# A hybrid encoder layer on one core: token norms on GpSimd, casts ahead of z evictions, and an earlier router for the first prompt tile

## The chip, the cores and the metric

The kernel runs on one core of a Trainium2 chip. The core has five engines that each run their own program and meet by semaphores: TensorE (PE: matmuls, with PEld for its weight loads), VectorE (DVE), ScalarE (ACT), GpSimd (POOL) and SyncE (SP), and 16 DMA engines. The metric is the device time of one execution in microseconds (us), lower is better; the median of several runs counts. Traces come from one profiled execution.

## The reference

One layer of a streaming encoder in fp32 over 9 tiles of 128 tokens: 1024 prompt tokens (8 tiles) and 8 streams of 16 sample tokens (one tile).

```python
h = rmsnorm(x, norm_mix)
z = h @ w_in                                   # 1024 -> 2816
o_r = groupnorm(retention(q, k, v, state))     # 8 heads of 64, chunked, with a carried state
o_a = sliding_window_attention(qa, ka, va)     # 8 query heads, 2 key heads, sinks, cached keys
x = x + concat(silu(g) * o_r, o_a) @ w_out
h = rmsnorm(x, norm_ffn)
q = (h @ w_q)                                  # 8 heads x 2 sides x 128
s = q . keys                                   # 128 keys a side
s1, i1 = top_k(s[side 0], 16); s2, i2 = top_k(s[side 1], 16)
sc, sel = top_k(s1 + s2, 16); e = i1 * 128 + i2 at sel
x = x + sum over 8 x 16 choices of softmax(sc) * gelu(h . u[e]) * v[e]
y = rmsnorm(x, norm_final)
```

A token chooses 128 of 16384 experts. A choice of a tile is one gather of 128 rows of u and v, 1 MB.

## The kernel before

The sample tile is tile 0, the prompt tiles are 1 to 8. For each tile there is a *front* (the mixer: retention, attention, w_out; then the router that finds the 128 experts of each token) and then 128 *choices*: GpSimd issues a gather (L571) into a ring of 6 buffers (7 after tile 0), DVE forms the dot product with h (L1466), ACT the gelu and the weight (L1127, L1129), and the row of v is added either by PE through a diagonal matrix (L984) or by DVE (L1501). In tile 0 DVE adds nearly all choices, since PE is then busy with the in-projection.

Every engine's program is written by generators that yield the *slot* in which their next piece is due, and a function `run` merges them slot by slot. Slots 0 to 169 are the front of tile 0; from slot 170 on each slot holds one choice, so the front of tile j runs between the choices of tile j − 1. The tables AT_SAMPLE, AT_FIRST and AT_PROMPT give the slots of the front's pieces for tile 0, tile 1 and the others, AT_FIRST and AT_PROMPT counted from the first choice of the tile before. A slot is an order, not a time: an engine waits where a semaphore makes it wait, and all that stands behind on that engine waits with it.

The in-projection z = h @ w_in is cut into 54 groups of one tile by 512 columns (256 for the last slice): groups 0 to 5 for the sample tile, 6 to 11 for tile 1, 12 to 53 for tiles 2 to 8. Each group is two halves of four k-steps on PE (L735; a step is two records in the trace, as are other fp32 matmuls), due at the slots of Z_SLOTS, from slices of w_in of up to 2 MB that SyncE loads (L588). ACT evicts a group (L1030) with the token's norm as its scale; groups 6 to 53 go to one of two buffers, from which SyncE stores them to DRAM (L627), and an eviction waits for the store of two groups earlier. Later the front of a tile loads its z back. SyncE's queue also loads w_q for the router, in sides of 512 KB for tiles 0 and 1 (L683) and then all 8 MB into place, once z is done (L689). The in-projection of tile 1 shares the last slots of the sample tile's front.

The sums of squares of the tokens: ACT squares (L1009), DVE adds up the eight k-steps (L1179) and PE adds over the partitions by a matmul with ones (L719; for the sample tile L715). GpSimd multiplies the tokens with the gain (L537).

```python
                    yield (0, 44, 45, 46, 47, 51, 52, 55, 56)[u]        # ACT, token_squares
...
                    yield (0, 45, 46, 47, 48, 53, 53, 62, 62)[u]        # DVE, token_sums
...
                    yield (7, 53, 53, 56, 56, 56, 56, 67, 67)[u]        # PE, token_sums
```

In the router of a tile DVE takes the 16 best of each side and of the candidates; ACT repeats the chosen places 16 times by a cast to bf16 (L1112), forms the exponential (L1113) and repeats the ranks by a second cast (L1116); DVE picks the row numbers with them (L1431 to L1437, twice) and forms the gate (L1449), which releases the tile's gathers. L822 is the product of the sample's queries with the cached states, L831 the transposes after the softmax, L1062 their copies.

## Time and profile before

| | |
|---|---|
| median of 3 runs | 3320.1 us (3317.74 to 3323.08) |
| profiled execution | 3321.59 us, span 3319.9 us |
| busy share PE / PEld / DVE / ACT / POOL | 84% / 42% / 69% / 39% / 43% |
| DMA | 1324.34 MB, mean 399 GB/s |
| queue of the gathers | 1208.03 MB, 88.6% of 16 engines' span |
| chain that ended last, by engine | DMA 43%, PE 31%, DVE 10%, ACT 9%, issue 5% |

The span runs from the first to the last instruction of the profiled execution; 1.7 us lie around it. A DMA share is the mean busy share of the 16 DMA engines. In rows of windows the busy times stand in the order PE, PEld, DVE, ACT, POOL, and the number after them is TensorE's granted clock as a share of its upper level: 1.00 is 2.4 GHz, 0.50 is 1.2 GHz.

### The profile page before, as it was taken

The page shows a single profiled execution, that of the slowest core. Times are in us where ns is not written, and L with a number is a line of the kernel's source. Part 1 is how long each engine was busy: PE and PEld are TensorE (multiplying, and loading weights), DVE is VectorE, ACT ScalarE, POOL GpSimd, SP SyncE. Part 2 cuts the span into 40 slices and gives each one's busy share as a digit, 9 for nine tenths or more (in the row PEclk, how much of TensorE's full clock was granted, in tenths as well). Part 3 has the DMA queues.
Part 4 walks back from the last instruction along what each step waited for, and adds up shares of the span by engine and source line. Part 5 has one row for each costly group of instructions (what it writes and reads, how often), then busy time and mean ns, then how long its engine had stood idle before and what let it go on. Part 6 is the DMA issues. An engine that isn't in the chain of part 4 may idle for free.

```text
span 3319.9 us, 29837 instructions
## 1 busy us (share of the span) xinstructions
PE 2789.2 (84%) x8950; PEld 1401.9 (42%) x8950; DVE 2286.5 (69%) x5206; ACT 1294.7 (39%) x3794; POOL 1412.0 (43%) x1179
## 2 busy tenths in 40 slices
PE   8978999378978897889788978897889788977877
PEld 5744456134523452345234523452345234522222
DVE  2458879866876677668767876687668766875444
ACT  2225222244344434543454345434543454343333
POOL 1014434244534463346345634464446344643332
PEclk8889999599999999999999999999999999999999
DMA  9479999999999999999999999999999999999998
GB/s 362 158 287 398 375 420 420 362 405 416 421 418 393 411 420 420 407 412 421 419 398 417 421 414 407 412 421 415 406 412 421 410 398 415 421 418 422 421 422 343
DMA packets 190178, 1324.34 MB, mean 399 GB/s; under 512 B 22064, under 2 KB 24752, under 8 KB 37936
## 3 DMA queue, kind: packets, MB, share of 16 engines
q0 software_dynamic: 165888, 1208.03, 88.6%
q1 hardware_dynamic: 23696, 113.40, 8.7%
q8 instruction: 70, 1.15, 0.1%
q10 hardware_dynamic: 432, 1.01, 0.1%
q14 instruction: 92, 0.75, 0.1%
HBM read 1303.61 MB, written 19.66 MB: 399 GB/s over the span
## 4 chain that ended last, share of the span: by engine, by line
DMA 43%; PE 31%; DVE 10%; ACT 9%; issue 5%; POOL 1%; SPq 0%; ACTq 0%; DVEq 0%
DMA ring_sb<-uv,expert_sb 42%; PE psum L984 17%; PE psum L735 6%; DVE ring_sb L1466 5%; DVE y_sb L1501 3%; ACT diag_sb L1135 2%; PE psum L957 2%; ACT weight_sb L1129 2%; DMA z<-gain_final_sb 1%; ACT L1127 1%; ACT weight_sb L1127 1%; ACT front_sb L1055 1%; PE psum L914 1%; POOL ring_sb L571 1%; DMA pool_sb<-w_in 1%
## 5 line engine op out<-in xcount | busy, mean ns | idle before, releaser
L984 PE MATMUL psum<-ring_sb,diag_sb 128*128 128x512 f32 x3728 | 1842.0, 627 | 466.1 <-ACT diag_sb L1135 465.4
L571 POOL DMA_INDIRECT ring_sb<-uv,expert_sb x1152 | 1392.4, 1209 | 1815.9 <-PE psum L984 1329.0
L1466 DVE SCALAR_TENSOR_TENSOR ring_sb<-ring_sb,h_sb 128x1024 f32<-128x1024 f32 x1152 | 1408.1, 1223 | 802.4 <-DMA ring_sb<-uv,expert_sb 791.1
L984 PEld LDWEIGHTS psum<-ring_sb,diag_sb 128*128 128x128 f32 x3728 | 671.8, 196 | 1430.8 <-ACT diag_sb L1135 838.0
L1127 ACT ACTIVATE weight_sb<-weight_sb 128x1 f32<-128x1 f32 x1152 | 232.5, 202 | 1592.4 <-DVE ring_sb L1466 1591.4
L1135 ACT ACTIVATE diag_sb<-ident_sb,weight_sb 128x128 f32<-128x128 f32 x932 | 374.1, 401 | 77.0 <-PE psum L984 47.3
L1129 ACT ACTIVATE weight_sb<-weight_sb,gate_sb 128x1 f32<-128x1 f32 x1152 | 339.2, 294 | 37.4
L1501 DVE SCALAR_TENSOR_TENSOR y_sb<-ring_sb,weight_sb,y_sb 128x1024 f32<-128x1024 f32 x211 | 270.3, 1281 | 71.2 <-ACT weight_sb L1129 71.1
L735 PE MATMUL psum<-pool_sb 128*128 128x512 f32 (+1 forms) x672 | 282.6, 574 | 13.8 <-ACT gain_final_sb L1030 13.8
L957 PEld LDWEIGHTS psum<-front_sb,pool_sb 128*128 128x128 f32 x1952 | 248.8, 192 | 87.0 <-issue 85.7
L957 PE MATMUL psum<-front_sb,pool_sb 128*128 128x128 f32 x1952 | 251.6, 275 | 1.1 <-ACT front_sb L1090 1.1
L735 PEld LDWEIGHTS psum<-pool_sb 128*128 128x128 f32 x672 | 129.6, 198 | 137.8 <-issue 133.7
L914 PE MATMUL psum<-w_out_sb,front_sb 128*128 128x512 f32 x288 | 126.3, 595 | 6.0 <-ACT front_sb L1079 6.0
L1466 DVE DVE_READ_ACCUMULATOR ring_sb<-ring_sb,h_sb 128x1 f32 x1152 | 94.6, 82 | 0.0
L914 PEld LDWEIGHTS psum<-w_out_sb,front_sb 128*128 128x128 f32 x288 | 54.1, 190 | 77.3 <-issue 65.5
L1030 ACT ACTIVATE gain_final_sb<-psum,x_rstd_sb 128x512 f32<-128x512 f32 (+1 forms) x48 | 31.2, 649 | 125.7 <-PE psum L735 71.9
L1127 ACT ACT_TABLE_LOAD x48 | 61.6, 1283 | 0.9
L1348 DVE FIND_INDEX8 front_sb<-front_sb 128x8 uint32<-128x128 f32 (+1 forms) x216 | 56.8, 263 | 0.0
L1349 DVE MATCH_REPLACE8 front_sb<-front_sb 128x128 f32<-128x128 f32 (+1 forms) x216 | 54.7, 253 | 0.0
L1163 DVE COPY held_sb<-held_sb 128x1 f32<-128x1 f32 x270 | 40.3, 149 | 19.3 <-ACT front_sb L1096 18.2
L1361 DVE FIND_INDEX8 front_sb<-front_sb 128x8 uint32<-128x128 f32 (+1 forms) x216 | 52.8, 263 | 0.0
L957 PEld LDWEIGHTS psum<-front_sb,ring_sb 128*128 128x128 f32 x352 | 42.4, 192 | 8.1 <-issue 8.1
(176 smaller groups left out, 1586.1 us busy)
## 6 DMA issues: line engine op xcount, KB each, us to landing
pool_sb<-w_in SPq DMA_DIRECT2D x14, 2048.0 KB, 10.1
ring_sb<-uv,expert_sb POOLq DMA_INDIRECT x1152, 12.3
ring_sb<-w_q SPq DMA_DIRECT2D x22, 512.0 KB, 10.3
front_sb<-z SPq DMA_DIRECT2D x8, 1408.0 KB, 10.3
z<-gain_final_sb SPq DMA_DIRECT2D x40, 256.0 KB, 9.7
pool_sb<-w_q SPq DMA_DIRECT2D x4, 2048.0 KB, 21.8
pool_sb<-w_q SPq DMA_DIRECT2D x10, 512.0 KB, 9.1
x_sb<-x SPq DMA_DIRECT2D x9, 512.0 KB, 8.6
```

What stands on the lines that cost most here:

```text
L571: eng.indirect_dma_start(out=uv[SLOT[n]], out_offset=None, in_=dr["uv"], in_offset=bass.IndirectOffsetOnAxis(ap=expert[:, j % 2, k:k + 1], ...
L735: mm = eng.matmul(bank(g % 2)[:, 0:w], tokens[j][:, k, :], rows[:, k, :], start=(k == 0), stop=(k == KC - 1))
L914: mm = eng.matmul(bank(6 + n), catT[:, k, :], w_out[:, k, n * BANK:(n + 1) * BANK], start=(k == 0), stop=(k == KC - 1))
L957: mm = eng.matmul(out, rows[:, k, :], hT[:, k, :], start=(k == 0), stop=(k == KC - 1))
L984: mm = eng.matmul(bank(b + half), diag[d % DIAGS][:, :], uv[SLOT[n]][:, D + half * BANK:D + (half + 1) * BANK], start=first, stop=last)
L1127: eng.activation(weight[:, one], weight[:, one], ACT.Gelu_apprx_tanh).then_inc(gl_ready, 1)
L1129: eng.activation(weight[:, one], weight[:, one], ACT.Copy, scale=gate[:, j % 2, one]).then_inc(weight_ready, 1)
L1135: eng.activation(diag[d % DIAGS][:, :], ident[:, :], ACT.Copy, scale=weight[:, one])\
L1348: eng.max_index(where16[:, g, 0:8], best16[:, g, 0:8], values[:, g, :])
L1349: last = eng.match_replace(spare[:, g, 0:values.shape[2]], best16[:, g, 0:8], values[:, g, :], LOWEST)
L1466: eng.scalar_tensor_tensor(out=u, in0=u, scalar=1.0, in1=h[:, :], op0=ALU.mult, op1=ALU.mult, accum_out=weight[:, k:k + 1]).then_inc(dot_r ...
L1501: eng.scalar_tensor_tensor(out=y[:, :], in0=uv[SLOT[n]][:, D:2 * D], scalar=weight[:, k:k + 1], in1=(x if first else y)[:, :], op0=ALU.mul ...
```

## The change

- **Norm sums of the prompt tiles.** GpSimd squares the tokens, folds 1024 columns to 512, 256 and 128 and then multiplies with the gain; ACT's squares and DVE's reductions go. PE sums the eight folds at slot 130, with the square root on ACT at slot 135 and the reciprocal on DVE at slot 136.
- **Start.** The sample's tokens are loaded into x, and the first slice of w_in in two halves; PE does half of group 0 before the token sum.
- **Group 6.** Its first half moves from slot 67 to slot 56.
- **Loads.** w_out follows the keys at slot 44. A fifth buffer for slices of w_in, in the ring, takes the slice of group 8 at slot 86; the first gather waits for group 8 (z_psum of 9).
- **Sample states.** Four buffers for the masked values instead of two, and a new order of that work.
- **Router.** The candidates are formed and chosen in two halves of four heads. For the sample tile the first half comes before the last sides, and the casts are due at slot 151, before, at slots 154 and 156. Tile 1's front is loaded 3 slots later, its router's sides come every 2.5 slots instead of 3, and its gate is due at slot 115 instead of 124. z is still stored by SyncE in its order.

The lines of the functions move: in the changed kernel L735 is L767, L822 is L854, L831 is L863, L860 is L892, L1030 is L1057, L1112 to L1116 are L1139 to L1143.

```diff
@@ tables
-    load=1, rope=(6, 7, 8, 9), rota=10, qkT=11, qaT=11, qkT_copy=(13, 14), sc=14, sw1=15, scT=16, sw0=16, qTd=17,
...
-    ms=49, rstd=51, h=51, hT=51, hT_copy=52, q=52, q_per=3, wide=1, cand=109, sc16=110, sc_per=2, width=115, exp_gate=116,
-    rank=119, pick=((118, 119, 120), (121, 122, 123)), gate=124)
+    load=4, rope=(8, 9, 10, 11), rota=12, qkT=13, qaT=13, qkT_copy=(15, 16), sc=16, sw1=17, scT=18, sw0=18, qTd=19,
...
+    ms=48, rstd=50, h=50, hT=50, hT_copy=51, q=51, q_per=2.5, wide=1, cand=(100, 103), sc_per=2, width=106,
+    exp_gate=107, rank=110, pick=((109, 110, 111), (112, 113, 114)), gate=115)
...
-    width=151, exp_gate=154, rank=156, pick=((153, 154, 155), (157, 158, 159)), gate=162)
+    width=151, exp_gate=151, rank=151, pick=((153, 154, 155), (157, 158, 159)), gate=162)
...
-           + ((67, 144), (145, 146), (147, 148), (149, 150), (151, 152), (153, 154))
+           + ((56, 144), (145, 146), (147, 148), (149, 150), (151, 152), (153, 154))
...
-W_SLOT = (0, 1, 2, 3) + (0, 1) * 7
+W_SLOT = (0, 1, 2, 3) + (0, 1) * 2 + (4,) + (0, 1) * 4 + (0,)
@@ GpSimd
-                    eng.wait_ge(squared, u + 1)
-                    eng.tensor_tensor(tokens[u], tokens[u], spread(gainT[:, :], 2, P), ALU.mult).then_inc(tokens_ready, 1)
+                    eng.wait_ge(xT_loaded[u], 16)
+                    if u:
+
+                        t = tokens[u].rearrange("p k t -> p (k t)")
+                        eng.tensor_tensor(folded[:, :], t, t, ALU.mult).then_inc(pool_step, 1)
+                        for i, w in enumerate((512, 256)):
+                            eng.wait_ge(pool_step, 3 * (u - 1) + i + 1)
+                            eng.tensor_tensor(folded[:, 0:w], folded[:, 0:w], folded[:, w:2 * w], ALU.add).then_inc(pool_step, 1)
+                        eng.wait_ge(pool_step, 3 * u)
+                        eng.tensor_tensor(sums[u - 1], folded[:, 0:P], folded[:, P:2 * P], ALU.add).then_inc(reduced, 1)
+                        eng.wait_ge(reduced, u)
+                    eng.tensor_tensor(tokens[u], tokens[u] if u else staged, spread(gainT[:, :], 2, P), ALU.mult)\
+                       .then_inc(tokens_ready, 1)
...
                 if n == 0:
                     eng.wait_ge(state_stored, 16)
+                    eng.wait_ge(z_psum, 9)
@@ SyncE
-                    yield 0 if i < 4 else Z_SLOTS[Z_LAST_OF_LOAD[W_PRIOR[i]]][1] + 1
-                    if i >= 4:
+                    if W_SLOT[i] == 4:
+                        yield 86
+                        eng.wait_ge(oTa_psum, 1)
+                    else:
+                        yield 0 if i < 4 else Z_SLOTS[Z_LAST_OF_LOAD[W_PRIOR[i]]][1] + 1
...
+                    if i == 0:
+                        first = w // 2
+                        eng.dma_start(w_slots[0][:, 0:first], dr["w_in"][:, 0:first]).then_inc(w_first_half_loaded, 16)
...
-                yield 66
-                eng.wait_ge(reduced, TILES - 1)
+                eng.wait_ge(ss_psum, 1)
                 eng.dma_start(w_out[:, :, :], dr["w_out"]).then_inc(w_out_loaded, 16)
...
-                            yield slot_of(0) + 4 if side < 3 else at(1, "q") + 3 * (side - 3) + 3
+                            yield slot_of(0) + 4 if side < 3 else at(1, "q") + int(2.5 * (side - 3)) + 3
@@ PE
-                    yield (7, 53, 53, 56, 56, 56, 56, 67, 67)[u]
+                    yield 130 if u else 10
...
-                        mm = eng.matmul(bank(3)[:, u:u + 1], diag[u % 2][:, :], ones[:, :], start=True, stop=True)
+                        if u == 1:
+                            eng.wait_ge(S_ready, HEADS)
+                        mm = eng.matmul(bank(2)[:, u:u + 1], sums[u - 1], ones[:, :], start=True, stop=True)
@@ ACT
-            def token_squares():
-                for u in range(TILES):
-                    yield (0, 44, 45, 46, 47, 51, 52, 55, 56)[u]
...
+            def token_norms():
+                yield 0
+                eng.wait_ge(xT_loaded[0], 16)
+                eng.activation(squares, x[:, :], ACT.Square).then_inc(squared, 1)
+                for i in range(2):
+                    yield 135 if i else 10
@@ DVE
-            def token_sums():
-
-                for u in range(1, TILES):
-                    yield (0, 45, 46, 47, 48, 53, 53, 62, 62)[u]
...
+                for g in range(SLICES - 1):
+                    yield from best_of_side(g)
+                if j == 0:
+
+                    yield from best_of_head(0)
+                yield from best_of_side(SLICES - 1)
+                if j:
+                    yield from best_of_head(0)
+                yield from best_of_head(1)
```

How the rows move on two engines. The first place is PE in the sample tile's front, from the last score products of the cached keys to the transposes that follow the softmax. Before, with diag the reduced squares and y_sb the tokens of tile 1:

```order
L719 MATMUL psum<-ones_sb,diag1_sb 128x1 [waits reduced]
L719 MATMUL psum<-ones_sb,diag0_sb 128x1 [waits reduced]
L822 MATMUL psum<-front_sb,ring_sb 128x16 [waits sample_loaded,qTd_ready]
L822 MATMUL psum<-front_sb,ring_sb 128x16 x31
L831 MATMUL psum<-ident_sb,front_sb 128x128 [waits p_ready]
...
L719 MATMUL psum<-ones_sb,diag1_sb 128x1 [waits reduced]
L719 MATMUL psum<-ones_sb,diag0_sb 128x1 [waits reduced]
L735 MATMUL psum<-pool_sb,y_sb 128x512 [waits z_ready,tokens_ready,w_slice_loaded0]
L735 MATMUL psum<-pool_sb,y_sb 128x512 x3
L860 MATMUL psum<-ident_sb,ring_sb 128x128 [waits z_ready,oTr_ready,qTd_ready,pT_ready]
```

The same place of the changed kernel:

```order
L842 MATMUL psum<-kaT_sb,front_sb 128x128
L767 MATMUL psum<-pool_sb,y_sb 128x512 [waits z_ready,tokens_ready,w_slice_loaded0]
L767 MATMUL psum<-pool_sb,y_sb 128x512 x3
L854 MATMUL psum<-front_sb,ring_sb 128x16 [waits sample_loaded,qTd_ready]
L854 MATMUL psum<-front_sb,ring_sb 128x16 x31
L863 MATMUL psum<-ident_sb,front_sb 128x128 [waits p_ready]
...
L892 MATMUL psum<-ident_sb,ring_sb 128x128 [waits z_ready,oTr_ready,qTd_ready,pT_ready]
```

The sums L719 are gone from here, and the half group of z stands ahead of the product with the cached states instead of behind the transposes.

The second place is ACT at the end of the sample tile's router, where the evictions of z groups 6 to 11 (gain_final_sb) meet the casts. Before:

```order
L1030 ACTIVATE gain_final_sb<-psum,x_rstd_sb 128x512 x3
L1030 ACTIVATE gain_final_sb<-psum,x_rstd_sb 128x256
L1112 CAST front_sb<-front_sb 128x2048
L1113 ACT_TABLE_LOAD
L1113 ACTIVATE front_sb<-front_sb 128x128
L1030 ACTIVATE gain_final_sb<-psum,x_rstd_sb 128x512
L1116 CAST front_sb<-front_sb 128x2048
L1030 ACT_TABLE_LOAD
L1030 ACTIVATE gain_final_sb<-psum,x_rstd_sb 128x512
```

The same place of the changed kernel:

```order
L1057 ACTIVATE gain_final_sb<-psum,x_rstd_sb 128x512 x2
L1139 CAST front_sb<-front_sb 128x2048
L1140 ACT_TABLE_LOAD
L1140 ACTIVATE front_sb<-front_sb 128x128
L1143 CAST front_sb<-front_sb 128x2048
L1057 ACTIVATE gain_final_sb<-psum,x_rstd_sb 128x512
L1057 ACTIVATE gain_final_sb<-psum,x_rstd_sb 128x256
L1057 ACTIVATE gain_final_sb<-psum,x_rstd_sb 128x512
```

Both casts now stand behind two evictions, before behind four and five.

## Rows read from the trace of the kernel before

**Rows 1.** Windows: length, busy us per engine, granted clock, DMA share, GB/s.

```profile
60.00:140.00 80.00, 69.64 (x294) 50.65 (x293) 35.70 (x45) 18.84 (x35) 11.53 (x7) 0.74 0.40 150
140.00:218.00 78.00, 70.18 (x384) 50.21 (x384) 45.37 (x252) 14.43 (x19) 0.00 (x0) 0.98 0.66 237
218.00:590.00 372.00, 338.82 (x1119) 183.16 (x1120) 303.02 (x528) 120.70 (x322) 149.08 (x115) 0.96 0.99 404
600.00:620.00 20.00, 4.90 (x15) 3.67 (x13) 19.17 (x64) 8.26 (x18) 6.95 (x6) 0.59 0.82 275
1030.00:1360.00 330.00, 282.28 (x912) 140.05 (x911) 236.29 (x564) 140.05 (x422) 157.65 (x128) 0.97 1.00 411
```

**Rows 2.** Timeline of POOL: the first gather.

```profile
218.41 1.90 POOL L571 DMA_INDIRECT ring_sb<-uv,expert_sb  x1 [131.44 <-DVE gate_sb L1449]
```

**Rows 3.** Chain that ended last, from the start to 120 us: start, length, what.

```profile
11.41 26.80 PE psum L735 x64
...
84.44 13.68 PE psum L822 x64
...
102.09 3.54 PE psum L735 x8
```

**Rows 4.** Windows: the prompt tiles' norm sums and what follows.

```profile
62.20:98.00 35.80, 28.42 (x121) 24.37 (x119) 17.25 (x14) 10.67 (x23) 9.33 (x5) 0.50 0.56 193
```

**Rows 5.** Groups of PE instructions, 62.2 to 84.4 us.

```profile
L719 PE MATMUL psum<-ones_sb,diag_sb 128*128 128x1 f32 x12 | 3.2, 359 | 2.8 <-DVE diag_sb L1179 2.8
```

**Rows 6.** Timeline of PE from the start.

```profile
7.02 3.54 PE L715 MATMUL psum<-ones_sb,x_sb 128*128 128x1 f32 x16 [7.02 <-ACT x_sb L1009]
```

**Rows 7.** The chain again, later: one half group.

```profile
269.04 5.20 PE psum L735 x8
```

**Rows 8.** Timeline of ACT, 92 to 108 us.

```profile
101.65 1.93 ACT L1062 COPY front_sb<-psum 128x1024 f32<-128x1024 f32 x2 [8.42 <-PE psum L831]
```

**Rows 9.** Groups of POOL instructions, 0 to 100 us.

```profile
L537 POOL TENSOR_TENSOR pool_sb<-pool_sb,gainT_sb 128x1024 f32<-128x1024 f32 x7 | 13.1, 1896 | 15.4 <-ACT w_out_sb L1009 15.4
```

**Rows 10.** Timeline of DVE in the sample tile's front.

```profile
47.52 0.69 DVE L1246 TENSOR_TENSOR front_sb<-front_sb,mode_sb 128x512 f32<-128x512 f32 x1 [7.39 <-ACT kaT_sb L1045]
```

**Rows 11.** Timeline of DVE around the sample tile's choice of experts.

```profile
191.79 0.29 DVE L1405 TENSOR_TENSOR front_sb<-front_sb 128x128 f32<-128x128 f32 x1
...
193.39 0.29 DVE L1422 TENSOR_TENSOR front_sb<-front_sb 128x128 uint32<-128x128 uint32 x1
204.10 1.22 DVE L1431 TENSOR_TENSOR front_sb<-front_sb,starts_sb 128x2048 bf16<-128x2048 bf16 x1 [10.42 <-ACT front_sb L1112]
...
206.62 2.29 DVE L1437 TENSOR_REDUCE front_sb<-front_sb 128x128 f32<-128x2048 bf16 x1
...
217.84 0.28 DVE L1449 TENSOR_TENSOR gate_sb<-front_sb,esum_sb 128x128 f32<-128x128 f32 x1
```

**Rows 12.** Timeline of ACT at the same place.

```profile
201.81 0.47 ACT L1030 ACTIVATE gain_final_sb<-psum,x_rstd_sb 128x256 f32<-128x256 f32 x1 [7.38 <-DMA z<-gain_final_sb]
202.18 1.89 ACT L1112 CAST front_sb<-front_sb 128x2048 bf16<-128x2048 uint32 x1
204.09 1.28 ACT L1113 ACT_TABLE_LOAD   x1
205.38 0.31 ACT L1113 ACTIVATE front_sb<-front_sb 128x128 f32<-128x128 f32 x1
...
210.42 1.89 ACT L1116 CAST front_sb<-front_sb 128x2048 bf16<-128x2048 uint32 x1
```

**Rows 13.** Timeline of the SP queue ahead of it.

```profile
209.78 0.33 SPq L588 DMA_DIRECT2D pool_sb<-w_in  x1
```

**Rows 14.** Timeline of the SP queue at the end of tile 0's choices.

```profile
619.56 2.20 SPq L689 DMA_DIRECT2D pool_sb<-w_q  x4
```

**Rows 15.** Timeline of DVE: the gate of tile 1.

```profile
643.74 0.28 DVE L1449 TENSOR_TENSOR gate_sb<-front_sb,esum_sb 128x128 f32<-128x128 f32 x1
```

**Rows 16.** Waits in tile 0: total us, times, longest us.

```profile
ACT gain_final_sb L1030 <- DMA z<-gain_final_sb: 42.5, 7, 13.1
```

More of the change, by code:

```diff
@@ L316, in program @@
         oTa = turned[:, 512:1024]
+        vm += [t.rearrange("p (b e) -> p b e", b=STREAMS) for t in (oTr, oTa)]
         bmask = sb("bmask", [P, STREAMS])
@@ L350, in program @@
         tokens = [t[:, :].rearrange("p (k t) -> p k t", k=KC) for t in (h, y)] + tokens
-        squares = [x[:, :], w_out[:, 0, :]]
+        staged = x[:, :].rearrange("p (k t) -> p k t", k=KC)
+        squares = w_out[:, 0, :]
+        folded = gain_final
+        sums = [t[:, :] for t in diag] + [weight[:, :], gate[:, 0, :], gate[:, 1, :]] + [expert[:, i, :].bitcast(F32) for i in range(2)]
         z_out = [gain_final[:, i * 512:(i + 1) * 512] for i in range(2)]
@@ L419, in program @@
         w_q_loaded = sem("w_q_loaded")
-        w_slice_loaded = [sem(f"w_slice_loaded{i}") for i in range(4)]
+        w_slice_loaded = [sem(f"w_slice_loaded{i}") for i in range(5)]
+        w_first_half_loaded = sem("w_first_half_loaded")
         q_side_loaded = [sem(f"q_side_loaded{i}") for i in range(5)]
@@ L728, in in_projection @@
                         yield Z_SLOTS[g][half]
+                        if g == 0 and half == 0:
+                            eng.wait_ge(w_first_half_loaded, 16)
+                        elif half == 0 or g == 0:
+                            eng.wait_ge(w_slice_loaded[W_SLOT[i]], 16 * W_TIMES[i])
                         if half == 0:
-                            eng.wait_ge(w_slice_loaded[W_SLOT[i]], 16 * W_TIMES[i])
                             eng.wait_ge(tokens_ready, j + 1)
@@ L941, in router @@
                         for half in range(2):
-                            yield at(j, "q") + per * side + half
+                            yield at(j, "q") + int(per * side) + half
                             if side == 0 and half == 0:
@@ L1170, in token_norms @@
                     eng.reciprocal(x_rstd[:, some], x_std[:, some]).then_inc(x_rstd_ready, 1)
-            def token_sums():
-                for u in range(1, TILES):
-                    yield (0, 45, 46, 47, 48, 53, 53, 62, 62)[u]
-                    eng.wait_ge(squared, u + 1)
-                    if u >= 3:
-                        eng.wait_ge(ss_psum, u - 1)
-                    eng.tensor_reduce(diag[u % 2][:, :], squares[u % 2].rearrange("p (k t) -> p t k", k=KC), AX.X, ALU.add)\
-                       .then_inc(reduced, 1)
             def states():
-                todo = sorted([(AT_VALUES[hh], 1, hh) for hh in range(HEADS)] + [(AT_STATE_SUM[hh], 0, hh) for hh in range(HEADS)],
-                              key=lambda a: (a[2] + 2 * (1 - a[1]), a[1]))
-                for due, values, hh in todo:
+                for due, what, hh in AT_STATE_WORK:
                     q, r = hh // 2, hh % 2
@@ L1189, in states @@
                     yield due
-                    if values:
+                    if what == "values":
                         if hh == 0:
```

97 lines of the change are left out of this document (48 added, 49 removed).

## The prediction

> **What bounds the kernel now.** I read the windows first [rows 1]. From 1030 to 1360 us, one prompt tile, the DMA share is 1.00 at 411 GB/s, and DVE is busy 236 of 330 us, ACT 140, PE 282: the gathers set the time there, and the change's edit of those tiles (the candidate sums cut in two, four small DVE instructions more) lies beside a full DMA and costs nothing; if DVE were the bound it would cost about a microsecond a tile. The stretch from 218 to 590 us, the sample tile's choices with the third pass of the in-projection beside them, has a DMA share of 0.99, with PE busy 339 of 372 us: nearly two bounds at once. Before the first gather it is otherwise: the share is 0.40 from 60 to 140 us and 0.66 from 140 to 218 us, which is 48 and 26.5 us of DMA time unused. The first gather starts at 218.41 us, released by the gate on DVE [rows 2]. So the time is the front up to that gather, then bytes over a full DMA. What shortens the front shortens the kernel, as long as the bytes that the front did not move are not handed on, and the DMA stays full afterwards.
>
> In the front the chain of waits is PE's nearly all the way [rows 3]: the in-projection from 11.41 us, the cached-state product L822 from 84.44 us, a half group of z at 102.09 us. After the router's scores it is DVE and ACT.
>
> **The change part by part: the front.** I add up how much earlier the first gather starts.
>
> *Start.* Before, PE's first group waits until 11.41 us for its 2 MB slice [rows 3], and the token sum L715 (3.54 us) runs ahead of it from 7.02 us [rows 6]. After, half a slice is enough. Scaled tokens bound the start: GpSimd's scaling takes 1.90 us [rows 9] and can start about a microsecond before 7.02 us, since it no longer waits for ACT's square; so PE starts near 8.0 us, 3.4 us earlier. But the token sum then stands between the two halves, on the path, and takes back up to its 3.54 us. I take +0.5 (−0.1 to +3.4).
>
> *Norm sums.* From 62.2 to 98 us PE is busy 28.42 of 35.80 us [rows 4], so it idles 7.4 us, all of it before L822 starts at 84.44; and the 12 records of L719 there take 3.2 us [rows 5]. After, these sums come at slot 130 and DVE's reductions are gone, so 10.6 us leave the path. GpSimd's part: per tile a square and a scaling at the 1.90 us of its one known product [rows 9], and adds over 512, 256 and 128 columns, by columns 0.95, 0.47 and 0.24 us: 5.5 us a tile as an estimate, 44 us for eight, from about 43 us on. Only the first tile is wanted early, by the half group that moves to slot 56, at about 72 us. If a fold took twice as long it would still be done by 55 us.
>
> *The half group moved ahead of L822.* It costs there 3.5 us (8 records at 102.09, after a dense stretch [rows 3]) to 7 us (all of it at half clock); the one at 269.04 us, which follows waiting, took 5.20 [rows 7]: I take −5.2. Its old place falls free: L831 ends at 101.65, where ACT's two copies start that the next product waits for (1.93 us, the first of them 0.97 [rows 8]), so that product starts at 102.6 instead of 105.63: +3.0. The granted clock of 62.2 to 98 us is 0.50, the 1.2 GHz level [rows 4], and L822's 13.68 us lie wholly in it. A half group of 8 records in 5.20 us instead of 3.54 is one in which the clock rose on the way; with such a dense piece right ahead of it, L822 may run in part at 2.4 GHz, where it would take 6.8. I take 9.0: +4.7 (0 to +6.8). Together with the norm sums 10.6 − 5.2 + 3.0 + 4.7 = +13.1 (6.6 to 18.9).
>
> *What lies beside it.* Four buffers for the masked values, a second square-root table load (1.28 us by [rows 12]) in the group norm that was shared before, the first head's candidates in DVE's wait ahead of the last sides, and the eight sums on PE inside the router: gains and losses of 0.5 to 1.8 us that I cannot tell apart; 0 (−2 to +2). The folds of GpSimd run beside DVE. DVE's reductions over one input ran beside GpSimd's products before without showing it; for an instruction with two SBUF inputs, such as L1246 at 47.52 us, 0.69 us [rows 10], the trace has no such meeting. Were each of the three on the path there held for one GpSimd instruction, that would be 3 × 1.90 = 5.7 us, which is half of the norm sums' gain; I take 0 and put it into the lower bound. The Trainium skill says this would happen: by "SBUF — State Buffer", section "Who interferes with whom", a DVE instruction with two SBUF inputs and a GpSimd instruction that reads SBUF exclude one another for the whole instruction. By that rule the sum is up to 5.7 us smaller; no row here shows it or denies it.
>
> *Casts.* Candidates are chosen at 192.08, the end of L1405 [rows 11]. The cast L1112 that repeats them starts only at 202.18, behind z evictions, one of which waited 7.38 us for a z store; the second cast L1116 starts at 210.42, behind another eviction [rows 12]; the gate is done at 218.12 [rows 11]. After, both casts stand behind the evictions of the z groups g6 and g7 alone, the first two of the four that stood ahead: cast 1.89 from 192.08 to 193.97, table load and exponential 1.6, second cast done at 197.5. DVE's first pick takes 4.8 us (204.10 to 208.91), from 193.97 to 198.8, the second the same to 203.6, then the sums and the gate 1.0 (the second cast's end at 212.31 and 4.8 give 217.1; the gate ends at 218.12): 204.6 instead of 218.12, +13.5. It falls to 8 if g7's eviction comes 5 us after the candidates.
>
> Sum: 0.5 + 13.1 + 0 + 13.5 = 27.1. The first gather starts near 191.3 us (bounds 184 to 200). Its new wait for nine z groups asks for g8, which PE ends before the gate, since its weights now have a slot of their own; behind the waiting gather stand all others.
>
> **Part by part: what is handed on.** *Deferred bytes.* Before, the load of 2 MB at 209.78 stands 8.6 us ahead of the first gather [rows 13], after, it goes with the gathers, and so does a z store of 256 KB: 2.3 MB at 411 GB/s is 5.6 us; −6 (−3 to −9). *First prompt tile at slot 115.* Between 600 and 620 us DVE is busy 19.17 of 20 us, with the router of tile 1 between the choices, and the DMA share is 0.82 [rows 1]: DVE is the bound. The 8 MB of w_q go out at 619.56 us [rows 14] and fill the DMA under the rest of that work, up to the gate at 644.02 [rows 15]. After, the router's work stands nine slots earlier and w_q's load still at the end of z: the 24.5 us that it covered have a share of 0.82 too, which loses 24.5 × 0.18 = 4.4 us; −4 (−10, if the denser sides hold z up on PE as well, to +6, if a gate nine slots ahead of tile 1's first gather ends a stall there).
>
> Net 27.1 − 6 − 4 = 17 us. The profiled execution takes 3321.6 us (span 3319.9 and 1.7 around it), 1.5 over the median of 3320.1, so 3304.5 for it and **3303 us** as a median.
>
> **The rivals.** Anything under 0.2%, 6.6 us, is not to be told from no change.
>
> *A. The clock stays at 1.2 GHz ahead of L822, and DVE meets the folds.* Speaks for it: the front's 0.50 [rows 4]. The front gains 27 − 4.7 − 2 (the half group at 7) − 4 = 16; net 6 to 8, 3313.
>
> *B. The clock stays up from the half group on, and w_q is covered as before.* Front +2 by L822 at 6.8, +2 by the half group, +3 at the start, nothing lost at tile 0's end, deferral 3: 34 − 3 = 31, so 3289.
>
> *C. The change moves the gather and not the end.* The bytes are the same, and PE is 91% busy from 218 to 590 us [rows 1]: if the third pass of z on PE, and not the gathers, sets when w_q can be loaded, an earlier gather only lengthens that stretch. For it: the two bounds are close. Against it: the DMA is at 0.99 there, so PE's slack is used. It gives 3320.
>
> *D. Slower: z evictions block ACT.* In tile 0's choices ACT waits 42.5 us in 7 waits for z stores [rows 16], with the weighing of choices queued behind the eviction, and the buffers behind that. SyncE stores z in its order, and w_q's sides, now every 2.5 slots instead of 3, stand between the stores with waits of their own. Today the ring covers it (DMA 0.99). If these waits doubled, the extra 42 us less 17 would be 3345; it decides once they add more than 17 us, at a total near 60. Against it: the sides add no instruction to that queue, they stand closer.
>
> **How the numbers follow.** Main case 0.55, A 0.17, B 0.13, C 0.10, D 0.05. The main case's own range is 3296 to 3310. Faster by over 6.6 us: main, B and two thirds of A, with the little that C leaves: 0.82. The same: the rest of A and most of C, 0.12. Slower 0.06. The range 3286 to 3315 takes in B and A and leaves C and D out.
>
> **What would show it.** The first gather between 184 and 200 us; L767 with y_sb directly ahead of L854, with L854's 64 records in 7 to 13.7 us by the granted clock; DVE free of reductions from 50 to 95 us; L1139 right behind the candidates and a gate 12 to 13 us later; GpSimd products of 5.5 us a tile from about 43 us. Wrong would be a gather that waits for z_psum, DVE instructions near 48 and 85 us that got longer, a DMA share under 0.9 from 520 to 640 us, or ACT waits for z stores well over 42.5 us.

## The result, and the profile after

The changed kernel is slower: 3331.7 us in the median of 17 runs (3321.7 to 3339.4), the kernel before 3322.4 us (17 runs, 3317.6 to 3326.7); the ratio is 1.0033, with a 95% interval of 1.0025 to 1.0041. The forecast was 3303 us, and so a faster kernel. The profiled execution of the changed kernel is one of its quick ones: 3325.8 us, span 3324.1.

In this profile the first gather did come as forecast. The timeline of POOL of the changed kernel (start, length, what; it answers to [rows 2]) and the chain of waits around the place of [rows 3]:

```profile
195.62 1.90 POOL L590 DMA_INDIRECT ring_sb<-uv,expert_sb  x1 [99.92 <-DVE gate_sb L1476]
```

```profile
9.43 6.39 PE psum L767 x8
15.81 1.68 PE psum L742 x16
17.49 20.73 PE psum L767 x56
...
75.33 5.85 PE psum L767 x8
81.17 8.43 PE psum L854 x64
89.60 3.51 PE psum L863 x16
```

195.6 instead of 218.4 us: the front is 22.8 us shorter. The start gives nothing here: PE begins at 9.43 instead of 11.41, the token sum (1.68) stands in between, and the 72 records of the first groups end at 38.22, 0.01 later than before. The half group and L854 took 5.85 and 8.43 us, where 5.2 and 9.0 were forecast. The transposed heads behind them, before and after:

```profile
105.63 0.22 PE psum L860 x2
```

```profile
94.20 0.49 PE psum L892 x2
```

At the end of the router the two casts and the gate, from the timelines of ACT and DVE (they answer to [rows 11, 12]):

```profile
182.70 1.90 ACT L1139 CAST front_sb<-front_sb 128x2048 bf16<-128x2048 uint32 x1 [4.24 <-DVE front_sb L1432]
184.62 1.28 ACT L1140 ACT_TABLE_LOAD   x1
185.91 0.31 ACT L1140 ACTIVATE front_sb<-front_sb 128x128 f32<-128x128 f32 x1
186.13 1.88 ACT L1143 CAST front_sb<-front_sb 128x2048 bf16<-128x2048 uint32 x1
```

```profile
195.04 0.28 DVE L1476 TENSOR_TENSOR gate_sb<-front_sb,esum_sb 128x128 f32<-128x128 f32 x1
```

The cast waits for DVE alone, and the gate is done 12.6 us after it starts; 12.5 had been worked out.

This is one execution. Eight of the kernels profiled below and here have the same front up to the first gather (after, e1, e5, e6, e7, e10, e12 and e13), and in their profiles it starts between 194.4 and 209.1 us, in five of the eight past 200; the median is 200.5, 18 us ahead of the kernel before. The difference lies ahead of the candidates: from their end to the end of the gate it is 12.7 us in each. Behind the transposes one and the same product takes 3.59 us in the profiles of after, e1, e10 and e13, where the granted clock from 100 to 120 us is 0.84 to 0.91 and the first gather starts by 200.1 us, and 6.84 us in those of e5, e6, e7 and e12, with a clock of 0.63 to 0.71 and a first gather from 200.8 us on. In the chains of after and of e12 (L912 there is L908):

```profile
97.09 3.59 PE psum L908 x32
```

```profile
99.56 6.84 PE psum L912 x32
```

A few us between the first gathers of two profiles are therefore not yet the work of an edit.

So the time is lost behind the first gather. Two windows of each kernel, up to its first gather and from there to the first gather of tile 1 (gather 128), in the columns of [rows 1]. Before:

```profile
0.00:218.40 218.40, 191.95 (x854) 131.44 (x854) 91.46 (x311) 47.34 (x72) 19.55 (x27) 0.89 0.65 248
218.40:660.90 442.50, 360.73 (x1159) 194.71 (x1160) 360.67 (x671) 138.30 (x370) 165.64 (x129) 0.89 0.98 398
```

After:

```profile
0.00:195.60 195.60, 179.97 (x838) 123.09 (x838) 78.25 (x307) 37.58 (x62) 54.50 (x59) 0.91 0.69 264
195.60:667.90 472.30, 372.98 (x1175) 200.27 (x1174) 358.30 (x674) 139.31 (x368) 164.24 (x129) 0.89 0.95 378
```

Tile 0's choices take 472.3 us instead of 442.5, 29.8 us longer, at a DMA share of 0.95 instead of 0.98. Unused DMA time (length times what the share lacks to 1; the shares are rounded, so each product is good to 1 to 2.5 us) falls by 15.8 us in the front (76.4 to 60.6) and grows by 14.7 in tile 0 (8.9 to 23.6). So the front's gain in unused time is given back; and the rate per unit of share is lower too, 398 instead of 406 GB/s (378/0.95 and 398/0.98), which over 472 us is some 9 us more. From gather 128 on the two kernels run alike: it comes 7.0 us later, and the last gather of all 4.3 us later (3298.7 against 3294.4).

Gathers are a ruler that both kernels share. The table has, for the profiled execution of each kernel, the start of gather 0 and the time between gathers 0, 64, 96 and 128, all read from the timeline of POOL; the ratio is to the kernel before, measured on the same chip. It holds the experiments too.

| kernel | median us | ratio, 95% interval | gather 0 | 0 to 64 | 64 to 96 | 96 to 128 |
|---|---|---|---|---|---|---|
| before | 3322.4 | 1 | 218.4 | 208.5 | 106.9 | 127.1 |
| after | 3331.7 | 1.0033 [1.0025, 1.0041] | 195.6 | 222.1 | 117.4 | 132.8 |
| e1_first_slots_back | 3308.1 | 0.9968 [0.9956, 0.9981] | 194.7 | 219.2 | 105.7 | 126.4 |
| e2_first_slots_alone | 3346.4 | 1.0077 [1.0064, 1.0090] | 223.6 | 214.8 | 117.9 | 130.8 |
| e3_casts_back | 3336.7 | 1.0042 [1.0027, 1.0056] | 213.8 | 213.8 | 117.8 | 131.2 |
| e4_z_stores_act | 3324.2 | 1.0007 [0.9996, 1.0018] | 209.5 | 217.4 | 114.1 | 134.0 |
| e5_late_gate | 3321.5 | 0.9991 [0.9979, 1.0003] | 203.0 | 222.0 | 117.9 | 120.7 |
| e6_stores_act | 3323.8 | 1.0008 [0.9999, 1.0016] | 202.7 | 219.2 | 112.7 | 134.0 |
| e7_slots_back_stores_act | 3313.6 | 0.9974 [0.9964, 0.9985] | 200.8 | 219.8 | 107.6 | 126.8 |
| e8_slots_back_half_back | 3308.6 | 0.9968 [0.9956, 0.9980] | 199.9 | 220.7 | 107.5 | 127.4 |
| e9_two_halves_early | 3320.0 | 0.9985 [0.9973, 0.9998] | 197.4 | 224.0 | 106.1 | 126.9 |
| e10_late_gate_sparse | 3315.9 | 0.9983 [0.9967, 0.9998] | 200.1 | 220.7 | 106.8 | 126.6 |
| e11_slots_back_casts_back | 3313.2 | 0.9965 [0.9955, 0.9976] | 209.0 | 209.5 | 106.6 | 128.2 |
| e12_wq_slice_early | 3331.4 | 1.0016 [1.0003, 1.0029] | 209.1 | 222.3 | 115.8 | 130.7 |
| e13_slots_back_wq_slice_early | 3316.4 | 0.9979 [0.9968, 0.9989] | 194.4 | 217.5 | 107.6 | 129.6 |

Medians of different chips differ by up to 4 us for the same kernel (before: 3319.8 to 3324.0), so kernels are compared by their ratios. 0.1% is 3.3 us.

### The profile page after: what moved, and what is told of

It reads as the page before. It is cut to its first block, busy times and chain, and to the rows that moved or that the text cites. A ratio compares the mean times of both kernels' runs of the same rounds, so it can differ in the third digit from the quotient of the medians.

```text
span 3324.1 us, 29878 instructions
## 1 busy us (share of the span) xinstructions
PE 2793.7 (84%) x8950; PEld 1400.8 (42%) x8950; DVE 2274.0 (68%) x5234; ACT 1287.8 (39%) x3786; POOL 1456.9 (44%) x1211
## 4 chain that ended last, share of the span: by engine, by line
DMA 43%; PE 31%; DVE 10%; ACT 9%; issue 5%; POOL 1%; SPq 0%; ACTq 0%; DVEq 0%
DMA ring_sb<-uv,expert_sb 40%; PE psum L1016 17%; PE psum L767 7%; DVE ring_sb L1493 5%; DVE y_sb L1528 3%; DMA z<-gain_final_sb 2%; ACT diag_sb L1162 2%; PE psum L989 2%; ACT weight_sb L1156 1%; ACT L1154 1%; ACT weight_sb L1154 1%; ACT front_sb L1082 1%; PE psum L946 1%; POOL ring_sb L590 1%; DMA ring_sb<-w_q 1%
## 5 line engine op out<-in xcount | busy, mean ns | idle before, releaser
L767 PE MATMUL psum<-pool_sb 128*128 128x512 f32 (+1 forms) x672 | 287.6, 583 | 23.8 <-ACT gain_final_sb L1057 23.8
L767 PEld LDWEIGHTS psum<-pool_sb 128*128 128x128 f32 x672 | 133.5, 204 | 151.9 <-issue 146.4
L1057 ACT ACTIVATE gain_final_sb<-psum,x_rstd_sb 128x512 f32<-128x512 f32 (+1 forms) x48 | 30.9, 646 | 98.5 <-DMA z<-gain_final_sb 54.9
## 6 DMA issues: line engine op xcount, KB each, us to landing
pool_sb<-w_in SPq DMA_DIRECT2D x12, 2048.0 KB, 10.9
```

Source lines behind the costliest of these rows:

```text
L767: mm = eng.matmul(bank(g % 2)[:, 0:w], tokens[j][:, k, :], rows[:, k, :], start=(k == 0), stop=(k == KC - 1))
```

## The experiments

### Is it tile 1's slots, or the stream of z?

Theory 1: the earlier and denser front of tile 1 costs the time. Theory 2: the stream of z groups through PE, ACT's eviction and SyncE's store sets the end of tile 0's choices, so that nothing before it counts.

**e1_first_slots_back**: AT_FIRST and the order of w_q's sides as before (the candidates stay in two halves), the short front stays.

```diff
-    load=4, ... q=51, q_per=2.5, wide=1, cand=(100, 103), sc_per=2, width=106, ... gate=115)
+    load=1, ... q=52, q_per=3, wide=1, cand=(109, 111), sc_per=2, width=115, ... gate=124)
```

> The changed kernel with the slots of tile 1's front as they were (gate at 124, a side of w_q every 3 slots); the shorter front of the sample tile stays. Theory 1, the earlier and denser router of tile 1 costs the time: the first gather stays near 196 us, gather 128 (tile 1's first) comes 15 to 20 us earlier than its 668, and the time is 3306 to 3314 us. Theory 2, the stream of z groups through PE, ACT's eviction and SyncE's store sets the end of tile 0's choices whatever the router does: gather 128 stays within 4 us of 668 and the time within 4 us of the changed kernel's 3332.

Measured: ratio 0.9968, 11 us faster than before; gather 128 at 646.0, 21.9 us ahead of the changed kernel. Theory 1 holds, by more than its 15 to 20 us.

**e2_first_slots_alone**: the kernel before with the new AT_FIRST and its order of w_q's sides, and nothing else (the candidates in one piece, at slot 100).

> The kernel before with nothing changed but the slots of tile 1's front (gate at 115, a side every 2.5 slots). Theory 1: the first gather stays at 218 us, tile 0's choices get 12 to 20 us longer, 3334 to 3342 us. Theory 2: the same time as before, 3322 within 3 us.

Measured: ratio 1.0077, 26 us slower; tile 0's choices take 463.5 us, 21.0 more than before, a little more than the 12 to 20 of theory 1, and the first gather comes 5.2 us later though nothing ahead of it was changed. Both directions give the slots the same price, 21 us by the gathers (22 and 26 us by the ratios). Theory 2 falls.

**e3_casts_back**: `exp_gate=154, rank=156` for the sample tile, all else changed.

> The changed kernel with the casts of the sample tile's router back at slots 154 and 156, behind the z evictions. Both theories: the first gather comes 8 to 14 us later, near 206 to 210 us. Theory 1: tile 0's choices keep their length of 472 us, so the time grows by about as much, 3338 to 3345 us. Theory 2: the z stream sets the end and its evictions come earlier, so the time stays within 4 us of 3332 or falls.

Measured: ratio 1.0042 against 1.0033 of the changed kernel; the intervals overlap, and the time is neither the 7 to 14 us longer of theory 1 nor shorter. The first gather came 18.2 us later, past the range: the candidates were done 8.8 us later (191.49 instead of 182.67), where the edit changes nothing, and from them to the gate it took 22.0 us instead of 12.65, which is the casts' part, 9.4. Tile 0's choices took 462.8 us, 9.5 less. What the casts save is not kept. e11, below, asks this again under the old slots.

**e4_z_stores_act**: ACT issues each z store behind its eviction.

```diff
+                    if g >= Z_FIRST:
+                        eng.wait_ge(z_ready, g + 1)
+                        eng.dma_start(dr["z"][ORDER[j]][:, z_slice(n)], z_out[b][:, 0:w]).then_inc(z_stored[b], 16)
```

> The changed kernel with each z store issued by ACT right behind its eviction instead of by SyncE in its order. Theory 1: ACT waits less for stores, but the choices from 64 to 128 lose the same 15 us: 3326 to 3334 us. Theory 2, with the stores in SyncE's order as what holds the z stream: ACT's waits for z stores fall from 54.9 us to under 30 and the time to 3308 to 3318 us.

Measured: ratio 1.0007, 9 us faster than the changed kernel and between the two; ACT's waits for z stores fell to one of 7.2 us, but 64 to 128 took 248.1 us against 250.2. Its front was 14 us longer already at the first of these stores, with a granted clock of 0.62 from 100 to 120 us, where the changed kernel's profile has 0.91; e6 moves the stores of the third pass alone.

### Which part of tile 1's slots?

Theory S: the denser sides hold z stores back. Theory R: the candidates, picks and gate stand where nothing covers them.

**e5_late_gate**: candidates to gate back at slots 109 to 124, the sides still every 2.5 slots, from slot 51.

```diff
-q_per=2.5, wide=1, cand=(100, 103), sc_per=2, width=106, exp_gate=107, rank=110, pick=((109, 110, 111), (112, 113, 114)), gate=115)
+q_per=2.5, wide=1, cand=(109, 111), sc_per=2, width=115, exp_gate=116, rank=119, pick=((118, 119, 120), (121, 122, 123)), gate=124)
```

> The changed kernel with the candidates, picks and gate of tile 1 back at slots 109 to 124; the sides stay dense (from slot 50, every 2.5 slots) and the mixer's slots stay as changed. Two parts of the 22 us that the slots of tile 1 cost are told apart. Theory R, the place of the candidates and the gate against the load of w_q: the stretch from gather 96 to 128 gets 10 us shorter and the time falls to 3310 to 3318 us. Theory S, the denser sides, whose loads stand with the z stores in SyncE's queue: the stalls at gathers 69 and 91 (16.8 and 8.5 us) and most of the loss stay, 3324 to 3332 us.

Measured: 0.9991, 14 us faster than the changed kernel; 96 to 128 falls from 132.8 to 120.7, 64 to 96 stays (117.9), and so do the stalls at gathers 69 and 91 (17.5 and 8.5; a stall is the time from the start of the gather before). The time lies between the two ranges. Both theories hold, each for its stretch: R for 12 us.

**e6_stores_act**: the stores of groups 12 to 53 by ACT (`if g >= 12`), in the changed kernel.

> The changed kernel with the z stores of the third pass (groups 12 to 53) issued by ACT right behind each eviction, the six of the sample's front still by SyncE. Theory S: the stalls at gathers 69 and 91 shrink to those of the kernel before or less, ACT's waits for stores fall under 20 us, and the time to 3312 to 3322 us. Theory R: the waits go but the time stays at 3326 to 3334 us, since gathers 96 to 128 take as long.

Measured: 1.0008, 8 us faster, between the two ranges by the ratio; the stall at gather 69 falls from 16.8 to 5.7 us, 64 to 96 from 117.4 to 112.7, and ACT's waits for stores behind the front (from 225 us) to 1.4 us. So SyncE's order is part of the cost of the dense sides, some 5 of 11 us there; the stall at gather 91 is still 6.8 us, and what holds the rest was not tested. **e7_slots_back_stores_act**, the same under the old slots:

> The short front with tile 1's old slots and the third pass's z stores issued by ACT. If SyncE's order costs time under the old slots too (stalls of 13.8 us at gather 69, 46.7 us of waits for stores): 3295 to 3303 us. If the ring covers those waits: the same as without, 3308 within 4 us.

Measured: 0.9974, not told apart from e1's 0.9968: under the old slots the ring of gather buffers covers these waits (38.9 us in e1 from 212 us on), as the second expectation had it.

**e10_late_gate_sparse**: as e5, with `q_per=3` and SyncE's loads every 3 slots.

> As the kernel with the late gate (candidates to gate at slots 109 to 124), but with the sides of w_q every 3 slots again; the mixer's slots stay as changed. Theory S, the density of the sides holds z stores back: the stalls at gathers 69 and 91 shrink to about 13.8 and 3.5 us, the choices from 64 to 96 take 106 us instead of 118, and the time is 3308 to 3312 us. If the mixer's slots, two or three later, are what costs: it stays at 3318 to 3325 us.

Measured: 64 to 96 takes 106.8 us, 11.1 less, and the stalls at gathers 69 and 91 are 13.8 and 6.0 us: S in the trace. The sum of the choices falls less, from 460.6 to 454.1 us, since e5's sides are done early and its last stretch is short; by the ratio, 0.9983 against 0.9991, it can't be told. The mixer's slots are left with 2.8 us (454.1 to e1's 451.3), which is not shown to be theirs: in e7, e8 and e9, with the old slots, the choices take 454.3 to 456.9 us.

How a side can hold a store back is seen in SyncE's queue. The changed kernel, around the last group of one slice of w_in:

```profile
408.49 0.43 SPq L653 DMA_DIRECT2D z<-gain_final_sb  x1
424.53 0.33 SPq L615 DMA_DIRECT2D pool_sb<-w_in  x1
424.90 0.43 SPq L710 DMA_DIRECT2D ring_sb<-w_q  x1
425.38 0.43 SPq L653 DMA_DIRECT2D z<-gain_final_sb  x1
425.86 0.43 SPq L710 DMA_DIRECT2D pool_sb<-w_q  x1
426.33 0.43 SPq L653 DMA_DIRECT2D z<-gain_final_sb  x1
```

and ACT there, with what its eviction waited for, then the gather behind it on POOL:

```profile
415.04 0.69 ACT L1057 ACTIVATE gain_final_sb<-psum,x_rstd_sb 128x512 f32<-128x512 f32 x1 [4.52 <-PE psum L767]
...
424.59 0.69 ACT L1057 ACTIVATE gain_final_sb<-psum,x_rstd_sb 128x512 f32<-128x512 f32 x1 [5.42 <-PE psum L767]
...
443.43 0.69 ACT L1057 ACTIVATE gain_final_sb<-psum,x_rstd_sb 128x512 f32<-128x512 f32 x1 [16.84 <-DMA z<-gain_final_sb]
```

```profile
446.39 1.41 POOL L590 DMA_INDIRECT ring_sb<-uv,expert_sb  x1 [15.09 <-DVE y_sb L1528]
```

The load of the next slice waits until PE is done with the old one (424.5); the store of the group evicted at 415.0 stands behind it and behind a side, and goes at 425.4, with 2.5 MB ahead of it. The second next eviction waits for that store until 443.4, and the choices' weights behind it on ACT, DVE's adds, and gather 69. In e1 the same eviction:

```profile
435.73 0.69 ACT L1057 ACTIVATE gain_final_sb<-psum,x_rstd_sb 128x512 f32<-128x512 f32 x1 [14.34 <-DMA z<-gain_final_sb]
```

Its store had gone out right behind the slice, 15.5 us ahead of the eviction; in the changed kernel it was 18.1.

### Why the early gate costs 12 us

Windows from gather 96 to 112 and from there to 128, of the changed kernel:

```profile
535.10:587.90 52.80, 39.07 (x123) 25.50 (x121) 52.56 (x176) 12.79 (x41) 18.46 (x17) 0.87 0.94 355
587.90:667.90 80.00, 22.59 (x44) 12.39 (x44) 53.79 (x69) 17.50 (x50) 22.14 (x17) 0.62 0.91 352
```

and of e5, with the gate late:

```profile
542.90:585.60 42.70, 35.09 (x120) 23.05 (x119) 42.66 (x87) 11.82 (x40) 21.59 (x17) 0.92 0.99 386
585.60:663.60 78.00, 25.45 (x50) 14.03 (x48) 64.51 (x159) 19.34 (x53) 20.85 (x16) 0.57 0.96 391
```

From 96 to 112 DVE has no gap in either: 9.9 us more DVE work are 10.1 us more time. From 112 to 128 the stretch is 78 or 80 us long whether DVE works 64.5 or 53.8 of it, for there the 8 MB of w_q come, at 622 us in both, behind the last z group. Work that was free under w_q's load was moved to where DVE is the bound.

**e12_wq_slice_early**: the piece of w_q whose place is free first is loaded ahead of the last z groups, in the changed kernel.

```diff
+                for g in (3, 0, 1, 2):
+                    if g == 3:
+                        yield max(Z_SLOTS[Z_LAST_OF_LOAD[16]][1] + 2, at(1, "q") + int(at_table(1)["q_per"] * SIDES) + 3)
+                        eng.wait_ge(q_psum, 2 * SLICES)
+                        eng.wait_ge(z_psum, Z_LAST_OF_LOAD[16] + 1)
```

> The changed kernel, with the last of the four 2 MB pieces of w_q loaded as soon as its place is free (after z group 46 and the last side) instead of with the others after the last z group. If the early gate costs its 12 us because DVE's router work between gathers 96 and 113 leaves the DMA idle and w_q comes only after it, the 2 MB fill idle DMA time there: gather 128's wait shrinks from 29.3 us to about 24.5 and the time falls by 4 to 6 us, to 3325 to 3328. If DVE alone sets that stretch and w_q's place does not matter, the time stays at 3331 within 2 us.

Measured: 1.0016 against 1.0033, the size that was expected (5.6 us) though the intervals overlap. The piece goes at 564.1 us, and the wait of gather 128 falls by 2.2 us, not 4.9; 96 to 128 by 2.1. It speaks for w_q's place, in half its size. **e13_slots_back_wq_slice_early**, the same on e1:

> The short front with tile 1's old slots, and the same early piece of w_q. There the router's work and w_q's load overlap already, from about gather 118 on; the piece goes into the part before, where the DMA share is 0.87: a gain of 1 to 4 us, 3304 to 3307 by the same measure as 3308 before; none, if the DMA has no room there.

Measured: no gain. The ratio is 0.9979 against 0.9968, with intervals that overlap, and 96 to 128 takes 3.2 us more: gather 108 waits 6.1 us where it was 2.3, right behind the piece. There was no room for it.

### What the front's parts are worth

**e8_slots_back_half_back**: e1 with the half of group 6 at slot 67 again.

> The short front with tile 1's old slots, and the first half of z group 6 back at slot 67. If the half group ahead of the cached-state product holds the clock up for it: that product takes 13.7 us again instead of 8.4, the first gather comes 2 to 6 us later and the time is 3309 to 3313 us. If it is the work and not the clock that counts: the first gather is 2 to 3 us earlier or the same, 3304 to 3308 us. The spread of the runs (3303 to 3315 with the half group in front) should be smaller if the clock behind it is what varies.

Measured: 0.9968, the same as e1. L854 takes 13.76 us again, where it takes 8.2 to 11.2 in the profiles with the half group ahead, so the half group does hold the clock up. The first gather comes 5.2 us later than in e1, but at 199.9 it lies within the 194.4 to 209.1 of the unchanged front. The time does not show it, and the spread of the runs (3304.9 to 3317.7) is no smaller.

**e9_two_halves_early**: e1 with half of group 7 at slot 67 as well.

> The short front with tile 1's old slots, and the first half of z group 7 moved to slot 67 as well, behind the transposes and ahead of the transposed heads, where the kernel before had a half group. Theory C, the granted clock behind the transposes (0.91 to 0.62 between 100 and 120 us in the profiles of the short front, 0.96 before) makes the front 6 to 9 us longer in some executions: with this dense piece the clock there is 0.9 or more, the first gather at 194 to 198 us, the time 3300 to 3306 us with a smaller spread. If the clock there is not set by what PE did ahead: the half costs its 3.5 us or nothing, the first gather stays at 195 to 203 and the time at 3306 to 3313 us.

Measured: the clock as theory C has it, the time not. The window of e9 and then that of e4, whose clock was lowest (columns as in [rows 1]):

```profile
100.00:120.00 20.00, 18.28 (x66) 9.84 (x67) 9.30 (x17) 3.11 (x5) 0.00 (x0) 1.00 0.27 105
```

```profile
100.00:120.00 20.00, 18.64 (x75) 15.12 (x75) 12.08 (x22) 3.66 (x5) 0.00 (x0) 0.62 0.28 105
```

The granted clock is 1.00, 2.4 GHz, in that stretch, the first gather at 197.4. But the ratio is 0.9985, 6 us slower than e1 with intervals that overlap, and the runs spread from 3309.9 to 3327.1. So the dense piece has not made the spread smaller, and a clock that is held up there is not yet time. The clock of that stretch is known for the profiled execution alone; what spreads the runs stays open.

**e11_slots_back_casts_back**: e1 with the casts behind the evictions.

> The short front with tile 1's old slots, and the casts back behind the z evictions. The first gather comes 8 to 13 us later, near 203 to 212 us by the clock. If what the front did not move is handed on to the choices as bytes over a full DMA, less is handed on, and the time grows by less than the gather: 3310 to 3317 us. If each microsecond of the front counts: 3317 to 3321 us.

Measured: 0.9965 against e1's 0.9968. The first gather comes 14.3 us later than in e1 and the time is the same. Of the 14.3, 9.3 are the casts' and 5.1 lie ahead of the candidates, where the two kernels are alike. From the candidates to the gate it takes 21.9 us in e11 and 12.7 in e1. In e11, from DVE, ACT and DVE again:

```profile
186.49 0.29 DVE L1432 TENSOR_TENSOR front_sb<-front_sb 128x128 f32<-128x128 f32 x1
```

```profile
192.56 1.89 ACT L1139 CAST front_sb<-front_sb 128x2048 bf16<-128x2048 uint32 x1
```

```profile
208.43 0.28 DVE L1476 TENSOR_TENSOR gate_sb<-front_sb,esum_sb 128x128 f32<-128x128 f32 x1
```

So the casts, half of the front's forecast gain, are worth nothing that can be measured. The windows of e11:

```profile
0.00:209.00 209.00, 189.86 (x854) 129.44 (x854) 80.33 (x307) 40.15 (x65) 54.64 (x59) 0.90 0.67 260
209.00:653.30 444.30, 359.54 (x1158) 193.56 (x1158) 359.75 (x675) 137.68 (x369) 162.41 (x128) 0.90 0.98 396
```

and e1:

```profile
0.00:194.70 194.70, 180.05 (x838) 123.00 (x838) 79.05 (x307) 37.57 (x62) 54.52 (x60) 0.91 0.69 266
194.70:646.00 451.30, 368.49 (x1175) 198.18 (x1174) 358.03 (x673) 138.56 (x368) 166.18 (x128) 0.90 0.98 395
```

By its first gather e11 has moved 54.32 MB, the kernel before 54.25, e1 51.72. The 2.6 MB that e1 has not moved cost it 6.3 us at 411 GB/s once the DMA is full; from gather 0 to 64 it needs 9.7 us more than e11, as much as the casts gave. e10, which has the casts in front and tile 1's slots partly changed, and is done with the candidates at the same time as e11 (187.17 and 186.78), shows where: its first gather comes 8.9 us earlier, its gather 16 only 0.5 us earlier (261.6 and 262.1). Gather 128 still comes 7.3 us later in e11's profile than in e1's; 5.1 of these are the difference ahead of the candidates.

## Why the prediction was wrong

**The front, right in sum in the profile of the result, and in part by luck.** The first gather was to come at 191.3 us (184 to 200); it came at 195.6, and at 200.5 in the median of the eight profiles of this front. *Norm sums* and the half group gave 11.4 us by the transposed heads, where 13.1 were forecast (the terms of that sum have their upper end at 16.9, not 18.9); by the candidates 9.4 were left (182.67 instead of 192.08). The *casts* gave what was worked out, 13.4. The *start* gave nothing instead of 0.5; in the experiments' profiles the groups that end at 38.22 here end between 36.3 and 38.2. That the granted clock behind the transposes moves the first gather by several us was no term of the sum. GpSimd's folds took about 6.5 us a tile instead of 5.5, out of the path.

**Deferred bytes, mis-sized.** −6 (−3 to −9) was forecast. In e1, which has the changed front and tile 1's old slots, gathers 0 to 64 take 10.7 us more than before, and 9.5 of these are there by gather 16. The windows from gather 0 to 16, before and of e1:

```profile
218.40:270.10 51.70, 35.34 (x84) 16.55 (x85) 30.60 (x44) 19.44 (x39) 18.41 (x17) 0.82 1.01 417
```

```profile
194.70:255.80 61.10, 45.67 (x104) 20.01 (x104) 30.39 (x44) 20.13 (x38) 16.84 (x16) 0.86 1.00 410
```

The DMA is full in both, and e1 moves 25.1 MB there instead of 21.5: 3.5 MB, 8.6 us at 411 GB/s. 2.5 MB of them are what the front had not moved, as forecast; the other 1.0 MB are gathered rows, so a gather more has landed by the time gather 16 goes out. Why, no run shows. ACT gives a place to look: the evictions that stood ahead of the casts now stand ahead of the choices' weights. In e1:

```profile
195.77 0.69 ACT L1057 ACTIVATE gain_final_sb<-psum,x_rstd_sb 128x512 f32<-128x512 f32 x1 [7.76 <-DMA z<-gain_final_sb]
205.86 1.28 ACT L1057 ACT_TABLE_LOAD   x1 [9.40 <-DMA z<-gain_final_sb]
...
209.15 0.20 ACT L1154 ACTIVATE weight_sb<-weight_sb 128x1 f32<-128x1 f32 x1
```

The first weight comes 14.5 us after the first gather, before 10.9. But in e4, with one such wait of 7.2 us left, gather 16 still comes 60.7 us after the first. The chain that ended last leads, in the changed kernel and in e1, from the last of these z groups on PE through two z stores (11.17 and 12.48 us, and 10.47 and 12.29), and the first gather is not on it; in the kernel before and in e11 it leads through the first gather.

**First prompt tile at slot 115, the step that failed.** −4 (−10 to +6) was forecast; it is −21 us, by e1 and e2 alike. I priced the gate's 24.5 us by the DMA share that they had, 0.82, and put the denser sides into the lower bound alone, as work on PE. The runs show two effects. The router's end costs 12 us (e5), since DVE has no gap from gather 96 on and its work is added whole, while the stretch with w_q keeps its length. The dense sides and the mixer's slots cost the other 9, the sides at least in part by z stores that leave later (e6, e10). Up to gather 128 e1's choices take 8.9 us more than before and those of the changed kernel 20.9 more than e1's: 22.8 − 8.9 − 20.9 = −7.0, the 7.0 us by which its gather 128 is late.

**The rivals.** C had the front's gain given back in tile 0, but by another mechanism: e1 and e2 show no fixed end of z, and the time came out 0.33% above that of the kernel before, where C has no change. D had the mechanism, SyncE's order and the sides' density, and the size at which it was to decide, a total of waits for stores near 60 us. From the first gather on, the changed kernel has 54.9 us in 7 waits by the measure of [rows 16], against 42.5 in 7 before; with the waits put down to the table load ahead of an eviction it is 64.9 in 8 against 47.9 in 8, 17.0 us more. But e1 has 57.5 us in 9 by that count and is faster than the kernel before, so the sum of waits does not decide: it does not say which of them the ring covers. The two that it does not cover (the stalls at gathers 69 and 91) grew by 4.2 and 5.1 us. A and B hung on the clock ahead of L854, which took 8.43 us, near the main case; the clock moved the front more behind the transposes, and no run gives that a price in the kernel's time.

## What to carry to other kernels

Where a transfer bound takes over behind a front, a shorter front is worth at most the idle transfer time that it removes and not the microseconds by which the first transfer comes earlier: bytes that the front no longer moves are moved later at full price (the casts brought the first gather 9 us forward, and by gather 16 next to nothing was left of it). Before work is moved forward, look at what covers it where it is: a late router under an 8 MB load was free, nine slots earlier it cost its whole DVE time. And in a queue that serves in order, count what stands between a store and the one who waits for it, at the place where the queue also holds a load.

The best versions here are the short front with tile 1's old slots (e1) and its variants e8 and e11, which the runs do not tell apart: 0.9965 to 0.9968 of the time before, 11 us. And a profile is one execution: the same front came to its first gather anywhere between 194.4 and 209.1 us, so a part of a front is judged between points that the edit bounds, and by the ratio of many runs.

## What the runs showed that I had not expected

VectorE and GpSimd did hold each other up where the folds ran. In the changed kernel, the timeline of DVE, and GpSimd's product of the tile in y with the gain:

```profile
47.53 0.87 DVE L1263 TENSOR_TENSOR front_sb<-front_sb,mode_sb 128x512 f32<-128x512 f32 x1 [7.39 <-ACT kaT_sb L1072]
...
78.16 1.24 DVE L1287 TENSOR_SCALAR nmx_sb<-mx_sb 128x8 f32<-128x8 f32 x1
```

```profile
47.93 2.22 POOL L554 TENSOR_TENSOR y_sb<-y_sb,gainT_sb 128x1024 f32<-128x1024 f32 x1
```

L1263 takes 0.87 us instead of 0.69 [rows 10], beside the end of a fold; L554 2.22 instead of 1.90, beside L1263; and a DVE instruction on 128 by 8 elements 1.24 us, beside a fold, where it takes 0.16 in the profiles of e5 and e8. It hangs on the moment at which they meet: L1263 takes 0.69 us in e11 and 1.16 in e8. That fits the exclusion that the Trainium skill states in "SBUF — State Buffer", section "Who interferes with whom", which the prediction named; the last of the three has one SBUF tensor, not two, and the section names tensor_scalar among those that can take the shared pair. Most of what it added on DVE, about a microsecond at L1287, fell under the half group at 75.33, which L854 follows on PE without a gap.
